# FFN down-projection of a streaming-encoder layer: plain product replaced by a seven-product scheme over quarters

### What is the reference?

```python
    up = rms_norm(x, g_pre_ffn) @ w_up
    buf = jnp.concatenate([conv_prev.astype(up.dtype), up], axis=1)
    conv = b_conv + sum(w_conv[i] * buf[:, i:i + t] for i in range(CONV_WIDTH))
    gate, val = jnp.split(conv, 2, axis=-1)
    ff = (jax.nn.gelu(gate) * val) @ w_down          # (1024 + 64, 2816) @ (2816, 1024)
    x = x + rms_norm(ff, g_post_ffn)
```

### Which lines change?

The down product becomes C = A B with A split into 512 prompt rows by 1408 hidden features (even and odd blocks of 128 features make the two halves) and B into 1408 features by 512 output columns. Seven products P1 to P7 of such quarters are run in the order P1, P2, P5, P6, P3, P7, P4, each in 11 steps of 128 features with four row tiles; a tile of one product fills one PSUM bank. Sums of A's quarters are made by POOL, 8 of the 11 during the up stage and 3 after it, and go through a DRAM array. Sums of B's quarters are made by POOL in place while the products run. DVE adds the finished products into rows in SBUF. The 64 sample rows ride along as a fifth stationary operand in 44 of the 77 steps: in P1 (even blocks, left columns; three steps behind the tiles' own steps), P2 (odd blocks, left columns), P3 (the sum of even and odd blocks with the lower right quarter) and P7 (even blocks with the difference of the right quarters). In the excerpt `r11`, `r21`, `r12` and `r22` are the quarters of `w_down`.

```diff
-    TEAMS = ((0, 1, 2, 3), (4, 5, 6), (7, 8))
-    PAIR = {0: 0, 1: 1, 2: 2, 3: 3, 4: 0, 5: 1, 6: 2, 7: 3, 8: 0}
-    PASSES = [(g, f) for g in range(len(TEAMS)) for f in range(FT)]
+    FP = FT // 2
+    DOWN = ("P1", "P2", "P5", "P6", "P3", "P7", "P4")
+    PASSES = [(j, p) for j in range(len(DOWN)) for p in range(FP)]
+    N = len(PASSES)
+    TEAM = 4
+    DOWN_BANKS = (4, 5, 6, 7, 1, 2, 3)
+    SAMPLE = TILES - 1
+    SUM_AT = {"P6": 0, "P7": 1, "P3": 2, "P5": 3}
+    EARLY_SUMS = 8
+    LAG = 3
     STEPS = ("A11", "S2", "A12", "S3", "A22", "S1", "S4")
     READ = {"A11": "p1", "S2": "v", "A12": "c11", "S3": "v7", "A22": "c21", "S1": "w", "S4": "c12"}
     HID = 4
-    BY_TILE = 3
+    BY_TILE = 4
 
...
+        def down_bank(j, t):
+
+            n = DOWN_BANKS[(TEAM * j + t) % len(DOWN_BANKS)]
+            return (psD if n < BANKS else ps_up)[:, n % BANKS, :]
+
...
+        def b_of(i):
+
+            j, p = PASSES[i]
+            return {"P1": r11, "P5": r11, "P6": r11, "P4": r11, "P2": lambda p: r21[:, p % 4, :],
+                    "P3": lambda p: r22[:, p, :], "P7": lambda p: r22[:, p, :]}[DOWN[j]](p)
+
...
+                def load_b(n):
+
+                    g, p = n // FP, n % FP
+                    if n >= 4 * FP + 4:
+                        sp.wait_ge(s("b_sums"), sum_of("T4", p - 4))
+                    elif n == 4 * FP:
+                        built(sp, ("down", 2 * FP - 1))
+                    elif 4 <= n < 4 * FP:
+                        e, q = (n - 4) // FP, (n - 4) % FP
+                        if e < 2:
+                            built(sp, ("down", n - 4))
+                        else:
+                            sp.wait_ge(s("b_sums"), sum_of(("T1", "T2")[e - 2], q))
+                    if g == 0 and p < 8:
+                        freed(2 * (FT - 2) + p // 2)
+                    if n == 8:
+                        used(sp, (FT - 1, STEPS.index("S1")))
+                    if n == FP:
+                        sp.wait_ge(s("prod"), 14 * FAST)
+                    f = 2 * p if g in (0, 2) else 2 * p + 1
+                    src = w_down[f][:, HALF:] if g in (2, 3) else w_down[f][:, 0:HALF]
+                    dst = (r11(p), r21[:, p % 4, :], r12[:, p, :], r22[:, p, :], r21[:, p % 4, :])[g]
+                    sp.dma_start(dst, src).then_inc(s(f"b_again{p % 4}" if g == 4 else f"b_ready{n % 4}"), 16)
+
...
+                    if DOWN[j] in SUM_AT:
+                        sp.wait_ge(s("sums_stored"), 16 * (p + 1))
+                        src = d.hs[p][:, SUM_AT[DOWN[j]], :]
+                    else:
+                        f = 2 * p if DOWN[j] == "P1" else 2 * p + 1
                         sp.wait_ge(s("hid_stored"), 16 * (f + 1))
-                    c = team_cols(g)
-                    sp.dma_start(hid[:, i % HID, 0:c.stop - c.start], d.hid[f][:, c]).then_inc(s(f"hid_ready{i % HID}"), 16)
-
...
+                def bring_hid(p):
+
+                    pool.wait_ge(s("hid_stored"), 16 * (2 * p + 2))
+                    if p:
+                        pool.wait_ge(s("sums_stored"), 16 * p)
+                    else:
+                        pool.wait_ge(s("t_lo"), 8)
+                    for f in (2 * p, 2 * p + 1):
+                        pool.dma_start(sums[:, 2 * (f % 2):2 * (f % 2) + 2, :].rearrange("p a c -> p (a c)"),
+                                       d.hid[f][:, GAP:GAP + SEQ]).then_inc(s("sums_ready"), 16)
+
+                def sum_hid(p, part):
+
+                    if part == 0:
+                        pool.wait_ge(s("sums_ready"), 32 * (p + 1))
+                    steps = ((3, 1, 3, ALU.add), (1, 1, 0, ALU.subtract)) if part == 0 else ((0, 3, 0, ALU.subtract), (2, 2, 0, ALU.subtract))
+                    for n, (dst, left, right, op) in enumerate(steps):
+                        if part:
+                            pool.wait_ge(s("hid_sums"), 4 * p + 2 + n)
+                        nc.gpsimd.tensor_tensor(sums[:, dst, :], sums[:, left, :], sums[:, right, :], op).then_inc(s("hid_sums"), 1)
+                    if part:
+                        pool.wait_ge(s("hid_sums"), 4 * p + 4)
+                        pool.dma_start(d.hs[p], sums[:]).then_inc(s("sums_stored"), 16)
+
+                def b_sum(which, p):
+                    if which == "T1":
+                        built(pool, ("down", p))
+                        b_landed(pool, 2 * FP + p)
+                        dst, left, right = r11(p), r12[:, p, :], r11(p)
+                    elif which == "T2":
+                        built(pool, ("down", 2 * FP + p))
+                        b_landed(pool, 3 * FP + p)
+                        dst, left, right = r11(p), r22[:, p, :], r11(p)
+                    elif which == "T3":
+                        built(pool, ("down", 4 * FP + p))
+                        dst, left, right = r22[:, p, :], r12[:, p, :], r22[:, p, :]
+                    else:
+                        built(pool, ("down", 3 * FP + p))
+                        pool.wait_ge(s(f"b_again{p % 4}"), 16 * (p // 4 + 1))
+                        dst, left, right = r11(p), r11(p), r21[:, p % 4, :]
+                    nc.gpsimd.tensor_tensor(dst, left, right, ALU.subtract).then_inc(s("b_sums"), 1)
+
...
+                    if f > PLAIN + 1 and (f - 6) // 2 < EARLY_SUMS:
+                        sum_hid((f - 6) // 2, f % 2)
...
+                    if f % 2 and (f - 5) // 2 < EARLY_SUMS:
+                        bring_hid((f - 5) // 2)
+                for p in range(EARLY_SUMS, FP):
+                    bring_hid(p)
+                    sum_hid(p, 0)
+                    sum_hid(p, 1)
+                for p in range(FP):
+                    b_sum("T1", p)
+                for p in range(FP):
+                    b_sum("T2", p)
+                for p in range(FP):
+                    b_sum("T4", p)
+                    b_sum("T3", p)
+                for t in range(TEAM):
+                    pool.wait_ge(s("half_squares"), t + 1)
+                    nc.gpsimd.tensor_tensor(part(lower, t, 1), part(lower, t, 1), g_row[:, HALF:], ALU.mult).then_inc(s("right_scaled"), 1)
...
                 def down(i, team):
-                    g, f = PASSES[i]
-                    key = ("down", i)
+                    j, p = PASSES[i]
+                    key, name = ("down", i), DOWN[j]
                     ready(key)
                     pe.wait_ge(s("split_lo"), i + 1)
-                    at, base = place(key) // 2, team_cols(g).start
-                    for m in team:
-                        if f == 0:
-                            free(m)
-                        c = slice(col(m) - base + shift(i), col(m) - base + rows(m) + shift(i))
-                        for h in range(2):
-                            w = slice(h * HALF, (h + 1) * HALF)
-                            last = three_passes(nc, pair(m)[0:rows(m), w], split[0][:, i % 2, c], split[1][:, i % 2, c], w_hi[:, at, w],
-                                                w_lo[:, at, w], f == 0, f == FT - 1)
-                            if f == FT - 1 and g == 2 and h == 0:
-                                last.then_inc(s("left_done"), 1)
-                        if f == FT - 1:
+                    if LAG <= i < FP + LAG:
+                        sample(i - LAG)
+                    if team[0] == 0 and name in ("P2", "P3", "P7"):
+                        last = sample(i)
+                        if p == FP - 1 and name in ("P2", "P7"):
+                            last.then_inc(s("sample_done"), 1)
+                    for t in team:
+                        if p == 0:
+                            free(j, t)
+                        c = slice(t * P, (t + 1) * P)
+                        last = three_passes(nc, down_bank(j, t), operand_a(a_hi, i)[:, c], operand_a(a_lo, i)[:, c], target(w_hi, key),
+                                            target(w_lo, key), p == 0, p == FP - 1)
+                        if p == FP - 1:
                             last.then_inc(s("done"), 1)
-                    if f < FT - 1 and m == TEAMS[g][-1]:
+                    if p < FP - 1 and len(team) == TEAM:
                         last.then_inc(s("passed"), 1)
 
-                def free(m):
-
-                    if m >= 4:
-                        before = max(x for x in range(m) if PAIR[x] == PAIR[m])
-                        pe.wait_ge(s("evac"), before + 1)
-                        if m == 7:
+                def sample(i):
+
+                    key, (j, p) = ("down", i), PASSES[i]
+                    name = DOWN[j]
+                    n, order = {"P1": (0, 1), "P2": (1, 2), "P3": (0, 4), "P7": (1, 3)}[name]
+                    if p == 0:
+                        pe.wait_ge(s("sample_lo"), order)
+                        if name == "P1":
+                            pe.wait_ge(s("w"), 2 * FAST)
+                        if name == "P3":
                             pe.wait_ge(s("tail_rows"), 1)
```

(173 more changed lines are left out.)

345 lines of the change are left out of this document (186 added, 159 removed).

### What does the profiler show before the change?

The page is one execution under the profiler, slowest core; times in us unless marked ns, Lnnn a source line. Parts: engine busy times, 40 slices in busy tenths (PEclk is TensorE's granted clock), DMA queues, the critical chain, the costliest instruction groups (busy, mean ns, idle before and its releaser), DMA issues. The chain is left out here.

```text
span 2136.8 us, 35593 instructions
## 1 busy us (share of the span) xinstructions
PE 2070.1 (97%) x13704; PEld 1953.3 (91%) x13704; DVE 1419.5 (66%) x2242; ACT 958.1 (45%) x1773; POOL 742.8 (35%) x499
## 2 busy tenths in 40 slices
PE   5999999998999999999999999999999999999998
PEld 5998999998899999998999978899999999988875
DVE  5956544443787788857556557598888888834565
ACT  4334534433777777754342122243333333423343
POOL 2333355554644454436565210003333334100000
PEclk9999999999999999999999999999999999999999
DMA  5434344768546555546666433311222222563654
GB/s 175 116 98 133 131 166 166 206 187 238 150 120 144 125 131 142 136 149 176 190 183 205 157 126 99 89 61 61 72 74 79 67 86 62 194 206 127 217 183 163
DMA packets 313278, 298.65 MB, mean 140 GB/s; under 512 B 51767, under 2 KB 275991, under 8 KB 313111
## 3 DMA queue, kind: packets, MB, share of 16 engines
q1 hardware_dynamic: 299776, 265.61, 42.8%
q10 hardware_dynamic: 11094, 22.65, 2.9%
q0 software_dynamic: 2240, 8.13, 1.0%
HBM read 210.03 MB, written 86.30 MB: 139 GB/s over the span
## 5 line engine op out<-in xcount | busy, mean ns | idle before, releaser
L1786 DVE TENSOR_TENSOR_SCAN p_rest<-p_rest 128x896 f32<-128x896 f32 (+7 forms) x128 | 215.0, 1692 | 78.4 <-ACT p_rest L1705 78.4
L1555 POOL TENSOR_TENSOR p_weights<-p_weights,p_rest 128x895 f32<-128x895 f32 (+7 forms) x128 | 162.4, 1275 | 202.6 <-DVE p_rest L1786 202.6
L3355 DVE TENSOR_TENSOR p_w_lo<-p_w_raw,p_w_hi 128x512 fp32r<-128x512 f32 (+1 forms) x168 | 161.0, 963 | 54.4 <-ACT p_w_hi L3147 54.3
L3147 ACT ACTIVATE p_w_hi<-p_w_raw 128x512 fp32r<-128x512 f32 (+1 forms) x186 | 139.3, 772 | 68.0 <-DVE p_rows L3374 37.0
L172 PE MATMUL p_psB<-hT_lo,w_hi 128*128 128x274 f32 (+2 forms) x528 | 161.4, 306 | 4.2 <-issue 2.4
L174 PE MATMUL p_psB<-hT_hi,w_lo 128*128 128x274 f32 (+2 forms) x528 | 159.2, 302 | 0.0
L173 PE MATMUL p_psB<-hT_hi,w_hi 128*128 128x274 f32 (+2 forms) x528 | 159.1, 301 | 0.0
L172 PE MATMUL ps_up<-mergedT_lo,p_w_hi 128*128 128x274 f32 (+1 forms) x488 | 149.2, 306 | 4.1 <-DVE p_rows L3438 1.7
L1130 DVE TENSOR_TENSOR p_x<-p_psB,p_x 128x274 f32<-128x274 f32 (+1 forms) x168 | 70.6, 436 | 118.8 <-PE p_psB L174 113.0
L174 PE MATMUL ps_up<-mergedT_hi,p_w_lo 128*128 128x274 f32 (+1 forms) x488 | 148.4, 304 | 0.0
L173 PE MATMUL ps_up<-mergedT_hi,p_w_hi 128*128 128x274 f32 (+1 forms) x488 | 148.3, 304 | 0.0
(11 more groups left out here) (456 smaller groups left out, 7053.1 us busy)
## 6 DMA issues: line engine op xcount, KB each, us to landing
p_w_raw<-in_w_down SPq DMA_DIRECT2D x66, 512.0 KB, 3.8
p_w_raw<-in_w_up SPq DMA_DIRECT2D x44, 512.0 KB, 5.1
hid_scratch<-p_rows ACTq DMA_DIRECT2D x22, 545.0 KB, 2.9
p_raw_more<-in_w_in SPq DMA_DIRECT2D x20, 512.0 KB, 5.2
w_raw<-in_w_in SPq DMA_DIRECT2D x20, 512.0 KB, 5.3
p_kT<-k_hi_scratch SPq DMA_DIRECT2D x32, 256.0 KB, 4.7
p_kT<-k_lo_scratch SPq DMA_DIRECT2D x32, 256.0 KB, 5.2
w_raw<-in_w_gate SPq DMA_DIRECT2D x16, 512.0 KB, 5.0
```

The lines of the kernel that those rows point to most:

```text
L1555: nc.gpsimd.tensor_tensor(wt[:, b % 6, 0:n - 1], wt[:, b % 6, 0:n - 1], rest[:, b % 4, 1:n], ALU.mult).then_inc(s("weights"), 1)
L1786: nc.vector.tensor_tensor_scan(src, src, src, 1.0, ALU.mult, ALU.bypass).then_inc(s("scanned"), 1)
L3147: nc.scalar.activation(target(w_hi, key), source(key), ACT.Copy).then_inc(s("w_hi"), 1)
L3355: nc.vector.tensor_tensor(target(w_lo, key), source(key), target(w_hi, key).bitcast(F32), ALU.subtract).then_inc(s("built"), 1)
```

### What were the times without the change?

| quantity | value |
| --- | --- |
| median of three runs | 2136.96 us |
| the profiled execution's own time | 2138.59 us |
| span of the profiled execution | 2136.8 us |
| PE busy, whole span | 2070.1 us (97%), 13704 matmuls |
| DVE busy | 1419.5 us (66%) |
| ACT busy | 958.1 us (45%) |
| POOL busy | 742.8 us (35%) |
| w_down loads by the SP queue | 66 of 512 KB, 3.8 us each to landing |
| hidden block stores by the ACT queue | 22 of 545 KB, 2.9 us each to landing |

### What happened to the run time?

The edit cost 1.3% of the run time.

The kernel became slower: 2163.08 us in the median (2158.91 to 2166.68, four runs) against 2136.59 us (2132.6 to 2137.41, four runs), a ratio of 1.0127 with a 95% interval of 1.0102 to 1.0152. The profiled execution took 2158.91 us, with a span of 2157.1 us; that is the fastest of the four, so its trace shows 20.3 us of the median's 26.5 us. It was 7.1 us ahead already where the up stage's convolutions begin, in code that the change leaves alone: VectorE's first convolution step starts at 1383.1 us in this trace and at 1390.2 us in the one before, and the six traces of the experiments have it between 1384.0 and 1389.5 us.

What follows compares the result with a forecast made beforehand. The prediction took the down stage as bound by TensorE and summed 2137 - 30.7 (matmuls removed) + 3 (new TensorE idle) + 5 (longer tail) = 2114 us, range 2105 to 2127.

Steps and rivals of the forecast that it cites:

- that term of 3 us: New TensorE idle from GpSimd's two more sums per block in the up stage, the down stage's start and bank hand-overs: 3 us.
- its strongest rival: Up stage: GpSimd blocks VectorE fully, 16 x 2.6 us; with down-stage weight waits about 45 us, giving 2146 us; slower: 0.06.
- The matmuls removed: Down stage: 1188 matmuls become 1056; the 132 that go, at 0.2329 us each, save 30.7 us, all on the path.
- The tail: After the last matmul: VectorE's work for the last two tile pairs makes it about 14 us, 5 us more than before.

### Why was the prediction wrong?

**The main cause, which the forecast had priced at nearly nothing.** The change puts 32 additions of 512 columns on GpSimd into the up stage. The forecast had put 3 us on these, the down stage's start and the bank hand-overs together; the up stage alone became 40.0 us longer (498.7 against 458.7 us, from VectorE's first convolution step to the first matmul of the down stage). Left out of the new kernel, the additions gave back 28 us (2163.1 to 2135.2 us); put alone into the old kernel they cost 32.0 us (2136.1 to 2168.1 us). GpSimd holds up VectorE's operations between SBUF arrays: the convolution step over 1090 columns went from 1354 to 1708 ns on average, while VectorE's additions that read PSUM kept their 0.43 us.

**The step that failed** is that term of 3 us. The forecast granted that VectorE has less room in the up stage, but put no price on the holds there, as if its idle time would swallow them. VectorE was idle for 75.1 of the stage's 458.7 us before the change and for 75.1 us of 498.7 us after it, while its busy time grew by 40.0 us, all of what the stage grew by. The idle time is three waits for ScalarE in each block, of 1.0, 1.4 and 1.4 us, inside one chain: convolution on VectorE, eviction of the last product behind it, ScalarE's start of the next convolution. Such waits don't shrink when VectorE's work gets longer: they were 42.8 us (36 waits) and 27.8 us (19 waits) before the change, and 42.8 and 27.9 us after it. TensorE was busy for 99.2% of that stage before the change, which had looked like a bound with room behind it; in truth the loop of VectorE and ScalarE was about as long as TensorE's, and TensorE already waited for its last addition eight times, up to 0.2 us each. With the additions on half their columns 11 of the 28 us were still lost (2146.35 us, one run), and VectorE's idle time stayed at 74.9 us. The forecast had named this way as its strongest rival, with GpSimd blocking VectorE for the full length of its additions, 16 x 2.6 = 42 us, and gave it too small a chance. The mechanism of that rival was right and its price too high: 30.4 us in 16 blocks, by the up stage with and without the additions, are 1.9 us a block and not 2.6. Its total of 2146 us was also added up wrongly: 45 us in place of the 3 us in 2114 us make 2156 us.

The Trainium skill, page "SBUF — State Buffer", section "SBUF: two separate sides", says that VectorE and GpSimd share one pair of ports by an exclusive lock, which a VectorE operation needs in a 2-port performance mode or, against a GpSimd operation that reads SBUF, with two SBUF inputs; whoever starts first keeps it for the whole instruction and the other waits. The traces agree: a low part of 0.68 us became 1.30 us beside a GpSimd operation of 1.30 us, the pair of convolution steps went from 2.7 to 4.63 us, and GpSimd's two additions beside that pair took 3.58 us, where one alone takes 1.3 us. One case went beyond the single instruction: a copy of two columns was held for 2.94 us, over two GpSimd operations of 1.3 us in a row.

**GpSimd's DMAs.** The forecast had given their issue no price. With their additions left out, the up stage was still 9.6 us longer than before, and adding loads and stores to the additions in the old kernel cost 7.7 us by the times and 4.3 us by the up stage in the traces. Two issues take 1.12 us of GpSimd, ahead of two weight sums, and in those eight blocks VectorE's copies beside the sums took about 1 us more than before. So the DMAs are worth 4 to 8 us. That their issue does it, and not their traffic, is read from these places in the traces; no run separates the two.

**The matmuls removed** were right in number and price (132 at 0.2329 us, 30.7 us), but the down stage gave only 19.0 us. The 1056 matmuls at that price are 245.9 us of the 259.9 us; 4.7 + 3.3 us are two long gaps and 2.2 us shorter waits for low parts. The 3.8 us that are left are about what the lower clock behind the two gaps explains: 14 and 19 matmuls started in the 6 us behind them instead of 26, worth 12 x 0.2329 = 2.8 us and 7 x 0.2329 = 1.6 us. The stage before had 2.2 us beyond its matmuls (278.9 against 276.7 us), so 14.0 - 2.2 = 11.8 us of the forecast gain went this way. The forecast had seen neither the late loads of hidden rows (the queue waits in order for sums of weights; read from the code and the trace, no run changed it) nor that a gap on TensorE's own path costs twice, by itself and by the clock behind it. What makes the first gap, at the stage's third step, stays open: splitting the sample rows into high and low parts later left the kernel at 2164.5 us.

**The tail** was right in its mechanism and a little small: 14 us forecast, 15.4 us measured, against 9.0 us before, since the first pair's work on VectorE ran 3.7 us past the last matmul and not 2.

With the up stage's additions taken away the rest of the change is about a draw: 19.0 us of gain in the down stage, less 6.4 us in the tail and the 9.6 us that stay in the up stage, leaves 3.0 us by the traces, and without the additions the kernel measured 2135.2 against 2136.1 us.

### What carries over to other kernels?

Work on GpSimd isn't free because GpSimd is idle: look at what VectorE does in those microseconds, and count overlaps with VectorE operations between SBUF arrays as VectorE time. The same 32 additions cost 28 us beside the convolution and about 15 us one weight sum later (2150.1 against 2135.2 us). And before idle time of an engine is counted as room, see whether it is waits inside the chain that feeds the bottleneck: these keep their length, and the bottleneck being 99.2% busy says nothing on how far behind the next loop is. Last, compare a stage between two traces from the same instruction and not from the same time: a window opened at 1480 us in both traces makes the up stage 32.9 us longer, and misses 7.1 us, because the new kernel's execution was ahead by that much when it got there.

### What did the runs show of the hardware that I had not expected?

After a gap of 4.7 us TensorE's granted clock was 0.50 (1.2 GHz) while it was busy for 5.73 of the next 6 us; after one of 3.3 us it was 0.72 over 6 us. In the first gap the clock fell in the last microsecond or so, before work began again (1.00 until 1891.0 us, 0.50 from 1892.0 us, the first matmul at 1892.3 us). In the second it was still 1.00 in the 4 us that hold the gap and fell after work had begun again: the matmuls from 2033.1 us started at nearly the full pace and those from 2034.7 us 0.43 us apart, at 0.50. In the up stage a wait of 2.56 us had a lower clock behind it (0.72 over 6 us) and one of 2.77 us had none. The Trainium skill, page "TensorE: Matmul & The Clock Gate", section "Part 1: The HAM clock gate", gives 1.2 GHz as the clock of an idle or cold array; the level behind both gaps, 0.50 of 2.4 GHz, agrees with it.

A VectorE copy of two columns, 0.16 us of work, was held for 2.94 us, until the second of two GpSimd operations in a row had ended. It had started while GpSimd was issuing two DMAs ahead of them, and the same happened in all eight blocks with such issues, also without the additions (2.91 to 2.97 us). In the blocks without them VectorE got in between: the copy took 0.78 us, to the end of the first operation, and a later copy 1.26 us.
